# The gather table's matmuls move behind the first expert pair's gate products, and the second pair's token transposes behind its down products

## The chip, the cores and the metric

One core of a Trainium2 chip runs the whole kernel. The metric is the time of one execution on the device, in microseconds (us). Three runs of the kernel before are shown, and one more execution that the hardware profiler took; every row below is from that one.

## What is computed

One step of a decoder layer for 512 prompt tokens and 8 sample tokens (520 in all) that share the weights. After the projection, attention and short convolution, each token goes to two of 32 experts (two in the best of four groups), and the results are added with weights:

```python
h = x + jnp.concatenate([a, c], axis=-1) @ w_out
g = jnp.argmax(lg, axis=-1)                      # best group of four
top_v, top_i = lax.top_k(le_g, TOP_K_IN_GROUP)   # two of its eight experts
w_sel = jax.nn.softmax(top_v, axis=-1) * p_g
...
hid = jax.nn.silu(t @ wg) * (t @ wu)             # 1024 -> 256, every expert
acc = acc + cw[:, None] * (hid @ wd)             # 256 -> 1024
```

The kernel computes only the tokens that chose an expert. All is float32. An expert's weights are 3 MB (gate, up and down of 1 MB each), 96 MB for all 32.

## The kernel before, in words

**Stages.** Five token tiles (four of 128 prompt tokens, one of 8 sample tokens) go through projection, attention, output projection and router. Then come the experts in 16 pairs. An expert has 64 slots for tokens, so a pair fills one tile of 128 rows. (A second pass for experts with more than 64 tokens exists behind a flag; its body is no part of the change.)

**One pair.** On PE: `pair` (line 1115) multiplies the pair's tokens, transposed in `xgT`, with the gate and up weights, 32 matmuls in two halves of four k-steps; `turn_tokens` transposes the next pair's gathered rows `xg` in eight steps; `pair_down` transposes the hidden product in two steps and multiplies with the down weights. ScalarE takes the silu of the gate half, VectorE makes the hidden product (`hidden`), copies the next pair's transposed tokens into `xgT` in two halves with the norm's gain (`tokens`), and copies one half of the down result out (`result`). GpSimd issues an indirect DMA that gathers a pair's rows from `hn_rows` in DRAM (`gather`, line 2255) and one that scatters its results (`scatter`, line 2263). There are three slots for weights and tokens: pair `i` uses slot `i % 3`.

**Which rows to gather** stands in the table `tbl`. VectorE places every token; for each tile and choice there is an `in_slot` (token by slot, 0 or 1) and a `named` (token by pair, its number). `tabulate` (called for all four groups) multiplies the two in 20 matmul records (ten matmuls, two records each) into bank 3, and VectorE adds a constant to it into `tbl[:, 0]` (tokens to gather) and `tbl[:, 1]` (rows to scatter to), and once more into `last_token`. Before and after this VectorE makes the choice weights `w12` and `weigh_by`; `weigh` on PE multiplies `in_slot` with these, in another 20 records of one column, and its result is wanted by the last pair only.

**Pair 0 has no gather.** Its rows are picked by matmuls from the tiles in SBUF (`pick_rows`, line 1012) into banks 0 and 1; VectorE copies them by `tokens(0, ...)`. Pairs 1, 2 and 3 are gathered by the first three indirect DMAs, all issued as soon as the table is there; the fourth gather waits for pair 1's token transposes.

**Order.** Each engine's program is written out by hand, and waits are on named semaphores. Around the change PE has

```python
for b in range(len(GROUPS)):
    tabulate(b)
pair(0, 0, 1, True)
turn_tokens(1, 1, 16)
pair_down(0, 0, 1, True)
weigh()
with pe.Fori(0, 4) as j:          # pairs 1 to 12
    ...
    pair(i, s, turn, False)
    turn_tokens(i + 1, ...)
    pair_down(i, s, turn, False)
```

**Weights.** SyncE's queue issues the weight loads in one fixed order and waits for free slots as it goes: half the gate and up weights of pair 3 into slot 0 once half of pair 0's gate products are done (`pair_half`), the other half once all are (`gu_done` 1), pair 3's down weights after pair 0's down products (`dn_done` 1), then pair 4's gate and up weights into slot 1 after pair 1's gate products (`gu_done` 2), its down weights after `dn_done` 2, and so on. The weights of pairs 0, 1 and 2 are loaded before the experts begin.

Of the kernel before, what the change touches and what calls it, by code (L numbers as in the profile page):

```python
# [42 lines left out]
PAIRS = E // 2  # L43
# [8 lines left out]
AWAY = (1 << 12, 1 << 13)  # L52
# [74 lines left out]
def build(nc, x_prompt, x_sample, cache_k, cache_v, state_conv, g_norm_mix, w_in, g_q, g_k, w_conv, g_attn_out,  # L127
# [3 lines left out]
    with ctx:  # L131
        def sb(name, shape, dt=F32):
            return ctx.enter_context(nc.sbuf_tensor(name, shape, dt))

        def sem(name):
            return ctx.enter_context(nc.semaphore(name))
# [6 lines left out]
        bank = [ctx.enter_context(nc.psum_tensor(f"bank{i}", [P, 512], F32)) for i in range(8)]  # L143
# [129 lines left out]
        tbl = sb("tbl", [P, 2, PAIRS], U32)  # L273
# [22 lines left out]
        last_token, last_weight = st[:, 146:147], st[:, 147:148]  # L296
# [17 lines left out]
        S = {n: sem(n) for n in names}  # L314
# [26 lines left out]
        class Chain:  # L341
# [12 lines left out]
            def step(self, ins):  # L354
                self.need(self.put(ins))
# [9 lines left out]
        GROUPS = [(0, 2), (2, 3), (3, 4), (4, 5)]  # L365
# [39 lines left out]
        def placed(m, n):  # L405
            first = {0: 0, 1: 2, 2: 8, 3: 12, 4: 14} if n <= 2 else {0: 2, 1: 4, 2: 8, 3: 14, 4: 16}
            return first[m] + n
# [226 lines left out]
        def _(pe):  # L634
# [368 lines left out]
            def pick_rows(m, chunks):  # L1003

                n, t = TILES[ORDER[m]], ORDER[m]
                pe.wait_ge(S["slot_ready"], placed(m, 2))
                for k in chunks:
                    if m == 0 and k % 4 == 0:
                        pe.wait_ge(S["op_evac"], 4 * NT + (1 if k == 0 else 3))
                        pe.matmul(bank[k // 4][:, :], ones[:, 0:64].bitcast(BF16), bc(zero.bitcast(BF16), 1, 256, [P, 256, 2]),  # L1010
                                  start=True, stop=False)
                    last = pe.matmul(bank[k // 4][:, (k % 4) * P:(k % 4 + 1) * P], x[0:n, t, k * P:(k + 1) * P],  # L1012
                                     picked[m][0:n, :], start=False, stop=(m == NT and k % 4 == 3))
                    if m == NT and k % 4 == 3:
                        last.then_inc(S["xg_turned"], 1)


            def tabulate(b):

                if b == 0:  # L1020
                    pe.wait_ge(S["op_evac"], 4 * (NT + 1))
                for m in range(*GROUPS[b]):
                    for i in range(2):
                        pe.wait_ge(S["slot_ready"], placed(m, 3 + i))
                        last = pe.matmul(bank[3][:, 0:2 * PAIRS], in_slot[:, i, m, :], named[:, i * T5 + m, :, :],
                                         start=(m == 0 and i == 0), stop=(m == T5 - 1 and i == 1))
                if b == len(GROUPS) - 1:
                    last.then_inc(S["tbl_done"], 1)

            def weigh():  # L1030

                pe.wait_ge(S["tbl_ready"], 3)
                pe.wait_ge(S["count_read"], len(GROUPS))
                for m in range(T5):
                    for i in range(2):
                        last = pe.matmul(bank[7][:, 0:1], in_slot[:, i, m, :], weigh_by[:, i, m:m + 1],
                                         start=(m == 0 and i == 0), stop=(m == T5 - 1 and i == 1))
                last.then_inc(S["tbl_done"], 1)
# [69 lines left out]
            pick_rows(4, range(4))  # L1108
            pick_rows(3, range(4, 8))
            pick_rows(4, range(4, 8))  # L1110
            for b in range(len(GROUPS)):
                tabulate(b)


            def pair(i, s, turn, first, split=False):

# [18 lines left out]
            def turn_tokens(i, s, turn):  # L1135
                pe.wait_ge(xg_sem[s], turn)
                pe.wait_ge(S["xg_evac"], 2 * i)
                for k in range(KD):
                    last = pe.transpose(bank[k // 4][:, (k % 4) * P:(k % 4 + 1) * P], xg[s][:, k * P:(k + 1) * P], ident[:, :])  # L1139
                    if k % 4 == 3:  # L1140
                        last.then_inc(S["xg_turned"], 1)
# [19 lines left out]


            pair(0, 0, 1, True)
            turn_tokens(1, 1, 16)
            pair_down(0, 0, 1, True)
            weigh()
            with pe.Fori(0, 4) as j:
                for n, s in enumerate((1, 2, 0)):
                    i = 3 * j + 1 + n
                    turn = j + 1 + (1 if s == 0 else 0)  # L1170
                    pair(i, s, turn, False)
                    turn_tokens(i + 1, (s + 1) % 3, 16 * (j + 1) + (16 if s == 0 else 0))
                    pair_down(i, s, turn, False)
# [328 lines left out]
        def _(dve):  # L1502
            chain = Chain(dve, S["dve_link"])

            def tt(out, a, b, op):
                return dve.tensor_tensor(out, a, b, op)  # L1506
# [421 lines left out]
            def tokens(i, gain=gain_f):  # L1928

                if isinstance(i, int) and i == 0:  # L1930
                    dve.wait_ge(rows_moved[ORDER[NT]], 16)
                else:
                    dve.wait_ge(S["gu_done"], i)
                for g in range(2):
                    dve.wait_ge(S["xg_turned"], 2 * i + g + 1)
                    tt(xgT[:, 4 * g:4 * g + 4, :], bank[g][:, :].rearrange("p (a b) -> p a b", a=4),
                       bc(gain[:, 4 * g:4 * g + 4], 2, P, [P, 4, P]), ALU.mult).then_inc(S["xg_evac"], 1)
# [55 lines left out]
            dve.tensor_scalar(flag[:, :], gm_max, float(SL), None, ALU.is_gt).then_inc(S["flag_ready"], 1)  # L1993

            tokens(0, gains[:, 22:30])
            dve.wait_ge(S["tbl_done"], 1)
            for wd in range(2):
                dve.tensor_scalar(tbl[:, wd, :], bank[3][:, wd * PAIRS:(wd + 1) * PAIRS], float(AWAY[wd]), None, ALU.add)\
                    .then_inc(S["tbl_ready"], 1)
            dve.tensor_scalar(last_token, bank[3][:, PAIRS - 1:PAIRS], float(AWAY[0]), None, ALU.add)  # L2000
            lg = logits[:, :, 0:G]
            step(tt(eg, lg, bc(gm, 2, G, [P, T5, G]), ALU.subtract))
            dve.engine_nop().then_inc(S["r_sub"], 1)
# [13 lines left out]
            step(tt(w12[:, 0, :], dd, pg, ALU.mult))  # L2017
            step(tt(w12[:, 1, :], w12[:, 0, :], e2, ALU.mult))
            tt(weigh_by, in_pair[:, :, :, PAIRS - 1], w12, ALU.mult).then_inc(S["tbl_ready"], 1)

            def hidden(i, first):
                dve.wait_ge(S["silu_done"], i + 1)
# [72 lines left out]
            with dve.If(more > 0):  # L2095
# [22 lines left out]
                a, b = cum_a, cum_b  # L2118
                for sh in (1, 2, 4, 8, 16):
                    lstep(dve.tensor_copy(b[0:1, 0:sh], a[0:1, 0:sh]))  # L2120
                    lstep(tt(b[0:1, sh:E], a[0:1, sh:E], a[0:1, 0:E - sh], ALU.add))
                    a, b = b, a
# [29 lines left out]
        def _(pool):  # L2152
# [21 lines left out]
            for c in range(QK_CHUNKS):  # L2174
# [4 lines left out]
                for cc, t, w in todo:  # L2179
# [6 lines left out]
                    for a in range(2):  # L2186
                        b = 1 - a
# [65 lines left out]
            def gather(s, tokens):  # L2253

                pool.indirect_dma_start(xg[s], None, hn_rows, bass.IndirectOffsetOnAxis(tokens, 0),  # L2255
                                        bounds_check=TOK - 1, oob_is_err=False).then_inc(xg_sem[s], 16)
# [6 lines left out]
                pool.indirect_dma_start(results, bass.IndirectOffsetOnAxis(choices, 0), yo[s], None,  # L2263
                                        bounds_check=CHOICES - 1, oob_is_err=False).then_inc(res_sem[s], 16)

            pool.wait_ge(S["tbl_ready"], 1)
            for i in range(1, WSLOTS + 1):
                gather(i % 3, tbl[:, 0, i:i + 1])
            pool.wait_ge(S["tbl_ready"], 2)
            pool.wait_ge(S["scattered"], 16)  # L2270
            for i in range(PAIRS - 1):
                if i + 4 < PAIRS:
# [70 lines left out]
```

## Time and profile before

| | |
|---|---|
| median of 3 runs | 599.81 us (599.09 to 602.03) |
| the profiled execution | 603.15 us, its span 601.5 us |
| PE busy | 552.0 us, 92% |
| VectorE busy | 278.9 us, 46% |
| ScalarE busy | 168.3 us, 28% |
| GpSimd busy | 156.6 us, 26% |
| bytes moved by DMA | 163.48 MB, mean 272 GB/s |

The span is the time from the first to the last profiled instruction; the execution's own time is 1.65 us longer. Busy time of a matmul record is modelled for its end. `PEld` is PE's weight load, `SPq` is SyncE's queue, which only issues transfers. A granted clock of 1.00 is 2.4 GHz, 0.50 is 1.2 GHz. In a row of the timeline `x32` is a number of records merged, and the bracket at its end is the idle time before them with what ended it.

### The profile page before, as it was taken

What the parts mean: (1) busy time and instruction counts of PE and PEld (TensorE: products, weight loads), DVE (VectorE), ACT (ScalarE), POOL (GpSimd) and SP (SyncE); (2) the same over time, 40 slices, a digit from 0 to 9 for tenths busy, and PEclk for the clock granted to TensorE, in tenths of its full rate; (3) what the DMA queues carried; (4) which work ended last, traced back from release to release, by engine and by line L of the source; (5) the groups of instructions that cost most, each with busy time, mean ns of one, the idle gap of its engine ahead of it and who ended that gap; (6) DMA issues with size and microseconds to landing.
All of it is one profiled execution on the core that took longest, in us unless ns stands there. A gap on an engine that the chain in (4) does not pass through costs nothing.

```text
span 601.5 us, 8410 instructions
## 1 busy us (share of the span) xinstructions
PE 552.0 (92%) x2972; PEld 322.4 (54%) x2972; DVE 278.9 (46%) x694; ACT 168.3 (28%) x386; POOL 156.6 (26%) x187
## 2 busy tenths in 40 slices
PE   6999999999999989999999999999987878789993
PEld 4798899897675655553555944333332223233321
DVE  5887677978314899614458631111210111111245
ACT  7445343423302647622322210100110000000013
POOL 0488788410001187610000021121110111100003
PEclk9999999999999999999999798999998899999998
DMA  7990332589586920049805759999999999999856
GB/s 277 278 289 24 121 145 79 182 250 310 180 210 200 405 104 2 3 138 392 350 35 212 278 177 379 409 420 419 421 422 420 423 417 422 420 421 419 349 225 244
DMA packets 48199, 163.48 MB, mean 272 GB/s; under 512 B 8666, under 2 KB 22042, under 8 KB 36872
## 3 DMA queue, kind: packets, MB, share of 16 engines
q1 hardware_dynamic: 41344, 144.93, 64.1%
q0 software_dynamic: 6528, 17.01, 7.8%
q10 hardware_dynamic: 288, 1.05, 0.4%
q8 instruction: 21, 0.34, 0.2%
q14 instruction: 18, 0.15, 0.1%
HBM read 151.06 MB, written 19.76 MB: 284 GB/s over the span
## 4 chain that ended last, share of the span: by engine, by line
PE 47%; DMA 16%; SPq 11%; DVE 7%; issue 3%; POOL 3%; ACT 3%; DVEq 0%; POOLq 0%; ACTq 0%
PE bank L1129 10%; DMA ring<-in_w_up_dram 10%; PE bank L1061 9%; SPq L533 8%; PE bank L1156 4%; DMA x<-q_rows 3%; SPq L546 3%; DMA ring<-results 2%; PE bank L1012 2%; PE bank L831 2%; POOL ring L2188 2%; PE bank L926 2%; PE bank L809 2%; PE bank L832 2%; PE bank L836 2%
## 5 line engine op out<-in xcount | busy, mean ns | idle before, releaser
L1129 PE MATMUL bank<-ring,work 128*64 128x512 f32 x512 | 121.2, 629 | 18.3 <-DMA ring<-in_w_up_dram 18.3
L1129 PEld LDWEIGHTS bank<-ring,work 128*64 128x64 f32 x512 | 39.7, 144 | 96.5 <-issue 82.4
L1506 DVE TENSOR_TENSOR work<-work,bank 128x256 f32<-128x256 f32 x16 | 6.7, 421 | 135.1 <-ACT work L1441 135.1
L752 PE MATMUL bank<-split 128*128 128x384 f32 x192 | 66.1, 344 | 0.1
L1156 PE MATMUL bank<-ring,work 128*64 128x512 f32 x256 | 58.5, 598 | 7.6 <-ACT work L1445 7.6
L753 PE MATMUL bank<-split 128*128 128x384 f32 x192 | 64.3, 335 | 0.0
L2255 POOL DMA_INDIRECT work<-hn_rows,tbl x15 | 15.2, 1016 | 107.7 <-PE bank L1139 92.4
L1441 ACT ACTIVATE work<-bank 128x256 f32<-128x256 f32 x16 | 6.1, 384 | 131.1 <-PE bank L1129 131.1
L1061 PE MATMUL bank<-ring 128*128 128x512 f32 x96 | 42.6, 595 | 0.0
L2188 POOL TENSOR_TENSOR ring<-ring 128x192 f32<-128x192 f32 (+1 forms) x40 | 38.8, 989 | 7.9 <-DVEq L1601 6.8
L2263 POOL DMA_INDIRECT results<-work,tbl x15 | 15.0, 1001 | 99.0 <-DVE work L2033 99.0
L1506 DVE TENSOR_TENSOR split<-ring,split 128x768 fp32r<-128x768 f32 (+1 forms) x35 | 37.5, 1105 | 6.1 <-PE bank L739 6.0
L783 PE MATMUL bank<-split 128*128 128x384 f32 x192 | 37.8, 338 | 0.5 <-DVE split L1506 0.5
L752 PEld LDWEIGHTS bank<-split 128*128 128x128 f32 x192 | 36.1, 188 | 3.3 <-issue 2.4
L1156 PEld LDWEIGHTS bank<-ring,work 128*64 128x64 f32 x256 | 17.0, 136 | 38.8 <-issue 27.4
L1362 ACT ACTIVATE ring<-ring,st 128x512 f32<-128x512 f32 (+3 forms) x48 | 26.6, 554 | 37.6 <-DVE st L1680 37.5
L753 PEld LDWEIGHTS bank<-split 128*128 128x128 f32 x192 | 36.1, 188 | 0.0
L2033 DVE COPY work<-bank 128x512 f32<-128x512 f32 x15 | 10.4, 692 | 52.9 <-PE bank L1156 52.9
L783 PEld LDWEIGHTS bank<-split 128*128 128x128 f32 x192 | 33.4, 188 | 1.7 <-DVE split L1506 1.0
L1061 PEld LDWEIGHTS bank<-ring 128*128 128x128 f32 x96 | 17.8, 190 | 20.6 <-issue 20.6
L1915 DVE SCALAR_TENSOR_TENSOR x<-bank,st,x 128x512 f32<-128x512 f32 (+1 forms) x20 | 14.9, 747 | 25.9 <-PE bank L1061 25.2
L1241 ACT ACTIVATE split<-ring 128x768 fp32r<-128x768 f32 x32 | 25.1, 833 | 3.1 <-DMA ring<-in_w_in_dram 3.1
(277 smaller groups left out, 873.2 us busy)
## 6 DMA issues: line engine op xcount, KB each, us to landing
ring<-in_w_down_dram SPq DMA_DIRECT2D x32, 1024.0 KB
ring<-in_w_gate_dram SPq DMA_DIRECT2D x28, 1024.0 KB
ring<-in_w_up_dram SPq DMA_DIRECT2D x28, 1024.0 KB
ring<-in_w_in_dram SPq DMA_DIRECT2D x7, 1536.0 KB, 11.3
results<-work POOLq DMA_DIRECT2D x1, 4160.0 KB, 24.5
x<-in_x_prompt_dram SPq DMA_DIRECT2D x8, 512.0 KB, 15.7
ring<-in_w_out_dram SPq DMA_DIRECT2D x2, 2048.0 KB, 16.1
ring<-in_w_gate_dram SPq DMA_DIRECT2D x8, 512.0 KB, 20.6
```

Source lines behind the costliest of these rows:

```text
L533: sp.dma_start(gate_up[s][h][:, o, :, :], w[0, ds(e, 1)].rearrange("e (p k) f -> p (e k) f", p=P)).then_inc(gu_in[s], 16)
L546: sp.dma_start(down[s][h], w_down[0, ds(e, 1)].rearrange("e (p k) n -> p (e k) n", p=P)).then_inc(dn_in[s], 16)
L752: pe.matmul(bank[n % 3][:, 0:CW], xT_high[:, k, cols], w_high[c][:, k, :], start=(k == 0), stop=False)
L753: pe.matmul(bank[n % 3][:, 0:CW], xT_low[:, k, cols], w_high[c][:, k, :], start=False, stop=False)
L783: last = pe.matmul(bank[n % 3][:, 0:CW], xT_high[:, k, cols], w_low[c][:, k, :], start=False, stop=(k == KD - 1))
L1061: last = pe.matmul(bank[g][:, :], src, wout[g % 2][:, k, :], start=(k == rng[0]), stop=(k == rng[-1]))
L1129: last = pe.matmul(bank[2][64 * h:64 * h + 64, :], xgT[:, k, 64 * h:64 * h + 64], gate_up[s][h][:, :, k, :], start=(k == 0), stop=(k == KD ...
L1156: last = pe.matmul(bank[4 + j][64 * h:64 * h + 64, :], hT[:, c, 64 * h:64 * h + 64], down[s][h][:, c, j * 512:(j + 1) * 512], start=(c == ...
L1241: act.activation(w_high[c][:, 2 * i:2 * i + 2, :], wchunk[c][:, 2 * i:2 * i + 2, :], ACT.Copy)\
L1362: act.activation(buf, buf, ACT.Exp, bias=nmax[:, u % 4:u % 4 + 1], scale=-1.0, accum_out=den[:, u % 24:u % 24 + 1]).then_inc(S["exp_done"], 1)
L1506: return dve.tensor_tensor(out, a, b, op)
L2188: last = pool.tensor_tensor(sv[:, :, a * half:(a + 1) * half], zv[:, :, b * half:(b + 1) * half], bc(rope_g[2 * (cc // 2) + 1][0:w, t, a * ...
```

## The change

The four `tabulate` calls move from ahead of `pair(0, ...)` to behind it, and `turn_tokens(1, 1, 16)` moves from behind `pair(0, ...)` to behind `weigh()`. On VectorE the three writes from bank 3 (the table's two and `last_token`) move from ahead of the weighing chain to behind it. The semaphore `tbl_ready` is therefore counted in another order: `weigh` waits for 1, the gathers for 2, the scatters for 3.

```diff
--- before.py
+++ after.py
@@ -1029,7 +1029,7 @@
 
             def weigh():
 
-                pe.wait_ge(S["tbl_ready"], 3)
+                pe.wait_ge(S["tbl_ready"], 1)
                 pe.wait_ge(S["count_read"], len(GROUPS))
                 for m in range(T5):
                     for i in range(2):
@@ -1108,9 +1108,6 @@
             pick_rows(4, range(4))
             pick_rows(3, range(4, 8))
             pick_rows(4, range(4, 8))
-            for b in range(len(GROUPS)):
-                tabulate(b)
-
 
             def pair(i, s, turn, first, split=False):
 
@@ -1161,9 +1158,11 @@
 
 
             pair(0, 0, 1, True)
-            turn_tokens(1, 1, 16)
+            for b in range(len(GROUPS)):
+                tabulate(b)
             pair_down(0, 0, 1, True)
             weigh()
+            turn_tokens(1, 1, 16)
             with pe.Fori(0, 4) as j:
                 for n, s in enumerate((1, 2, 0)):
                     i = 3 * j + 1 + n
@@ -1993,11 +1992,6 @@
             dve.tensor_scalar(flag[:, :], gm_max, float(SL), None, ALU.is_gt).then_inc(S["flag_ready"], 1)
 
             tokens(0, gains[:, 22:30])
-            dve.wait_ge(S["tbl_done"], 1)
-            for wd in range(2):
-                dve.tensor_scalar(tbl[:, wd, :], bank[3][:, wd * PAIRS:(wd + 1) * PAIRS], float(AWAY[wd]), None, ALU.add)\
-                    .then_inc(S["tbl_ready"], 1)
-            dve.tensor_scalar(last_token, bank[3][:, PAIRS - 1:PAIRS], float(AWAY[0]), None, ALU.add)
             lg = logits[:, :, 0:G]
             step(tt(eg, lg, bc(gm, 2, G, [P, T5, G]), ALU.subtract))
             dve.engine_nop().then_inc(S["r_sub"], 1)
@@ -2017,6 +2011,12 @@
             step(tt(w12[:, 0, :], dd, pg, ALU.mult))
             step(tt(w12[:, 1, :], w12[:, 0, :], e2, ALU.mult))
             tt(weigh_by, in_pair[:, :, :, PAIRS - 1], w12, ALU.mult).then_inc(S["tbl_ready"], 1)
+
+            dve.wait_ge(S["tbl_done"], 1)
+            for wd in range(2):
+                dve.tensor_scalar(tbl[:, wd, :], bank[3][:, wd * PAIRS:(wd + 1) * PAIRS], float(AWAY[wd]), None, ALU.add)\
+                    .then_inc(S["tbl_ready"], 1)
+            dve.tensor_scalar(last_token, bank[3][:, PAIRS - 1:PAIRS], float(AWAY[0]), None, ALU.add)
 
             def hidden(i, first):
                 dve.wait_ge(S["silu_done"], i + 1)
@@ -2263,10 +2263,10 @@
                 pool.indirect_dma_start(results, bass.IndirectOffsetOnAxis(choices, 0), yo[s], None,
                                         bounds_check=CHOICES - 1, oob_is_err=False).then_inc(res_sem[s], 16)
 
-            pool.wait_ge(S["tbl_ready"], 1)
+            pool.wait_ge(S["tbl_ready"], 2)
             for i in range(1, WSLOTS + 1):
                 gather(i % 3, tbl[:, 0, i:i + 1])
-            pool.wait_ge(S["tbl_ready"], 2)
+            pool.wait_ge(S["tbl_ready"], 3)
             pool.wait_ge(S["scattered"], 16)
             for i in range(PAIRS - 1):
                 if i + 4 < PAIRS:
```

PE's instructions behind the last picked row of pair 0. L1025 is `tabulate`, L1129 the gate products, L1139 the token transposes, L1147 and L1156 the two parts of `pair_down`, L1036 `weigh`. Before:

```order
L1025 MATMUL bank<-work 128x32 [waits slot_ready,op_evac]
L1025 MATMUL bank<-work 128x32 [waits slot_ready] x9
L1129 MATMUL bank<-ring,work 64x512 [waits gate_up_loaded0,xg_evac]
L1129 MATMUL bank<-ring,work 64x512 x7
L1129 MATMUL bank<-ring,work 64x512 [waits xg_evac]
L1129 MATMUL bank<-ring,work 64x512 x7
L1139 MATMUL bank<-ident,work 128x128 [waits xg_evac,xg_in1]
L1139 MATMUL bank<-ident,work 128x128 x7
L1147 MATMUL bank<-ident,work 128x128 [waits act_done,down_loaded0]
L1147 MATMUL bank<-ident,work 128x128
L1156 MATMUL bank<-ring,work 64x512 [waits ht_evac]
L1156 MATMUL bank<-ring,work 64x512 x7
```

And after the change, where line numbers behind 1110 are three less (L1129 is L1126, and so on); the first half of the gate products now follows the picked rows, and this piece begins with the second half:

```order
L1126 MATMUL bank<-ring,work 64x512 [waits xg_evac]
L1126 MATMUL bank<-ring,work 64x512 x7
L1025 MATMUL bank<-work 128x32 [waits slot_ready,op_evac]
L1025 MATMUL bank<-work 128x32 [waits slot_ready] x9
L1144 MATMUL bank<-ident,work 128x128 [waits act_done,down_loaded0]
L1144 MATMUL bank<-ident,work 128x128
L1153 MATMUL bank<-ring,work 64x512 [waits ht_evac]
L1153 MATMUL bank<-ring,work 64x512 x7
L1036 MATMUL bank<-st,work 128x1 [waits count_read,tbl_ready]
L1036 MATMUL bank<-st,work 128x1 x9
L1136 MATMUL bank<-ident,work 128x128 [waits xg_evac,xg_in1]
L1136 MATMUL bank<-ident,work 128x128 x7
```

The two `tabulate` rows (ten matmuls) went from ahead of the gate rows to behind them, and the two transpose rows went from behind the gates to behind `weigh`.

VectorE's instructions from pair 0's second token copy on. L1998 and L2000 are the three writes from bank 3, L1506 is a helper for all two-operand steps, L2033 the copy of the down result. Before:

```order
L1506 TENSOR_TENSOR work<-bank,gains 128x512 [waits xg_turned]
L1998 TENSOR_SCALAR tbl<-bank 128x16 [waits tbl_done]
L1998 TENSOR_SCALAR tbl<-bank 128x16
L2000 TENSOR_SCALAR st<-bank 128x1
L1506 TENSOR_TENSOR rt<-logits,rt 128x20
...
L1506 TENSOR_TENSOR st<-work,st 128x10 [waits dve_link]
L1506 TENSOR_TENSOR work<-work,bank 128x256 [waits silu_done]
L1506 TENSOR_TENSOR work<-bank,gain_f 128x512 [waits xg_turned,gu_done]
L1506 TENSOR_TENSOR work<-bank,gain_f 128x512 [waits xg_turned]
L2033 COPY work<-bank 128x512 [waits dn_done]
```

And now (line numbers behind 1110 differ a little here too):

```order
L1505 TENSOR_TENSOR work<-bank,gains 128x512 [waits xg_turned]
L1505 TENSOR_TENSOR rt<-logits,rt 128x20
...
L1505 TENSOR_TENSOR st<-work,st 128x10 [waits dve_link]
L2017 TENSOR_SCALAR tbl<-bank 128x16 [waits tbl_done]
L2017 TENSOR_SCALAR tbl<-bank 128x16
L2019 TENSOR_SCALAR st<-bank 128x1
L1505 TENSOR_TENSOR work<-work,bank 128x256 [waits silu_done]
L1505 TENSOR_TENSOR work<-bank,gain_f 128x512 [waits xg_turned,gu_done]
L1505 TENSOR_TENSOR work<-bank,gain_f 128x512 [waits xg_turned]
```

The three writes from bank 3 now stand between the last step of the weighing chain and pair 0's hidden product.

## Rows read from the trace of the kernel before

**Rows 1.** The page: DMA share in 40 slices, and the chain's shares by engine.
```profile
DMA  7990332589586920049805759999999999999856
...
PE 47%; DMA 16%; SPq 11%; DVE 7%; issue 3%; POOL 3%; ACT 3%; DVEq 0%; POOLq 0%; ACTq 0%
```

**Rows 2.** Stretches: engines' busy us (instructions), granted clock, DMA share, GB/s.
```profile
343.00:351.00 8.00, 8.00 (x62) 6.24 (x62) 3.82 (x20) 1.55 (x3) 1.21 (x2) 0.99 0.00 2
...
372.00:374.00 2.00, 1.52 (x13) 1.07 (x14) 1.53 (x3) 0.77 (x2) 0.18 (x1) 1.00 0.64 184
...
374.00:560.00 186.00, 161.39 (x742) 59.57 (x744) 28.50 (x50) 16.97 (x37) 23.98 (x24) 0.96 1.01 419
```

**Rows 3.** Waits of PE, 374 to 560 us: us in total, times, longest.
```profile
PE bank L1129 <- DMA ring<-in_w_up_dram: 18.3, 8, 4.4
```

**Rows 4.** Timeline of SyncE's queue: start us, us, what is issued.
```profile
351.95 0.33 SPq L541 DMA_DIRECT2D ring<-in_w_gate_dram  x1
...
355.38 0.33 SPq L541 DMA_DIRECT2D ring<-in_w_gate_dram  x1
...
372.05 0.33 SPq L533 DMA_DIRECT2D ring<-in_w_gate_dram  x1
```

**Rows 5.** Timeline, PE and VectorE, 344 to 372 us: start us, us, instruction.
```profile
344.49 0.69 DVE L1506 TENSOR_TENSOR work<-bank,gains 128x512 f32<-128x512 f32 x1 [1.30 <-PE bank L1012]
...
346.01 2.32 PE L1025 MATMUL bank<-work 128*128 128x32 f32 x20
...
346.21 0.69 DVE L1506 TENSOR_TENSOR work<-bank,gains 128x512 f32<-128x512 f32 x1 [1.02 <-PE bank L1012]
...
348.25 7.09 PE L1129 MATMUL bank<-ring,work 128*64 128x512 f32 x32
...
355.27 1.09 PE L1139 MATMUL bank<-ident,work 128*128 128x128 f32 x8
...
355.87 0.42 DVE L1506 TENSOR_TENSOR work<-work,bank 128x256 f32<-128x256 f32 x1 [4.85 <-ACT work L1441]
...
356.20 1.28 DVE L1506 TENSOR_TENSOR work<-bank,gain_f 128x512 f32<-128x512 f32 x2
...
356.43 0.41 PE L1147 MATMUL bank<-ident,work 128*128 128x128 f32 x2
...
357.32 3.65 PE L1156 MATMUL bank<-ring,work 128*64 128x512 f32 x16 [0.47 <-ACT work L1445]
...
360.90 2.39 PE L1036 MATMUL bank<-st,work 128*128 128x1 f32 x20
...
363.22 8.78 PE L1129 MATMUL bank<-ring,work 128*64 128x512 f32 x32
```

**Rows 6.** Timeline of VectorE: the table's writes, and the weighing's last step.
```profile
348.36 0.26 DVE L1998 TENSOR_SCALAR tbl<-bank 128x16 uint32<-128x16 f32 x2 [1.46 <-PE bank L1025]
...
350.85 0.17 DVE L1506 TENSOR_TENSOR st<-work,st 128x10 f32<-128x10 f32 x1
```

**Rows 7.** The first gather in the timeline, and the third by its line.
```profile
349.49 1.11 POOL L2255 DMA_INDIRECT work<-hn_rows,tbl  x1 [14.69 <-DVE tbl L1998]
...
L2255 POOL DMA_INDIRECT work<-hn_rows,tbl x1: 991/991/991, 352.2 to 352.2; - x1
...
DMA to landing us min/median/max: 8.1/8.1/8.1
```

**Rows 8.** All gathers (line 2255): from issue to landing, where the trace tells it.
```profile
DMA to landing us min/median/max: 8.0/8.2/9.9
```

**Rows 9.** The clock: a stretch at half of it, and work at both.
```profile
333.62 2.95 PE L1012 MATMUL bank<-work,x 128*128 128x128 f32 x22
339.93 3.56 PE L1012 MATMUL bank<-rt,x 128*128 128x128 f32 x16
...
364.00:367.00 3.00, 3.00 (x8) 0.74 (x7) 0.00 (x0) 0.00 (x0) 0.00 (x0) 0.50 1.03 418
...
377.41 7.04 PE L1129 MATMUL bank<-ring,work 128*64 128x512 f32 x32
```

## The prediction

> **What bounds the kernel now.** I read the page first. The 16 DMA engines are full for the last two fifths of the span, but the chain that ended last gives more of itself to PE (47%) than to them (16%) [rows 1]. Such shares are means over unlike stages, so I went on to the table of stretches [rows 2]: from 343 to 351 us the DMA engines stand still (0.00), in 372 to 374 they are partly idle (0.64), and from 374 to 560 they are full without a break (1.01, 419 GB/s). After 374 the kernel is a stream of expert weights: PE waits 18.3 us in eight waits, the longest 4.4, for a gate or up load [rows 3]. Whatever moves the start of this unbroken stream moves the end of the kernel; what is gained ahead of it and does not reach it is lost.
>
> What starts it? The queue of SyncE [rows 4]: slot 0 is refilled by halves at 351.95 (half of pair 0's gate products) and 355.38 (all of them), its down weights behind pair 0's down products, and the next load, the gates of experts 8 and 9 for slot 1, is issued at 372.05, as soon as pair 1's gate products on PE end (363.22 + 8.78 = 372.00 [rows 5]). The queue had just run dry then, which is the idle piece of 372 to 374. So **the end of pair 1's gate products sets the start of the stream**, and I follow the change to that instant. Against an error in this: the loads behind it come in a fixed number, and nothing between 374 and 560 is idle, so a shift there should arrive at the end whole.
>
> **The change, part by part.** The times that follow are of the profiled execution, which took 603.15 us with a span of 601.5; the median of the three runs is 599.81, so 3.34 lower. I take the shift from the trace and add it to the median.
>
> 1. *Tabulate leaves the place ahead of the first gate products.* It is 20 matmul records, 346.01 to 348.33; pair 0's gates start at 348.25 [rows 5]. Their inputs are ready without it: the first half of the tokens leaves VectorE at 344.49 + 0.69 = 345.18, the second at 346.21 + 0.69 = 346.90, and the second is wanted only half of 7.09 us into the products. The gates start 2.24 earlier, at 346.01, and end at 353.10. The refills of slot 0 at 351.95 and 355.38 come 2.24 earlier too. On the end this is worth nothing by itself: slot 0's bytes were all moved before 372.05 in any case, and now the queue would run dry some 2 us sooner.
>
> 2. *Tabulate stands behind the gates, in the place that pair 1's token transposes had.* It ends at 353.03 + 2.32 = 355.35. Before, the eight transposes (1.09 us from 355.27) filled PE's wait for the hidden product, whose transposes could start at 356.43. Now VectorE has three writes (the table's two and the last pair's tokens) ahead of the hidden product. The first two took 0.26 from 348.36, 0.03 behind tabulate's end [rows 6]; I count 0.35 for all three, so they run from 355.38 to 355.73, the product (0.42) ends at about 356.15, and its transposes start at 356.25. The down products (0.89 behind that, 3.65 long) end at 360.8 instead of 360.97. Of the 2.24 us gained, 0.2 is left. The weighing chain of VectorE that now stands ahead of the table writes began behind them and ended at 350.85 + 0.17 = 351.02 [rows 6], so 2.5 us; it has the time from 346.90 to 355.38: free. The removed wait for the third count of `tbl_ready` in weigh costs and gives nothing.
>
> 3. *Weigh* (2.39 us, from 0.07 before the end of the down products) ends at about 363.1, and *only then* come the token transposes. They, VectorE's copy and the gates are now a chain: four transposes (0.55), a copy (0.64, half of 1.28) and some 0.1 of hand-over [rows 5], so 1.3 us from the first transpose to the first gate matmul. Were nothing else late, pair 1's gates would start at 364.4 rather than 363.22: **1.2 us later**.
>
> 4. *The gathers* are what is late. The first is issued 1.13 behind the first table write (348.36, 349.49), the third at 352.2 [rows 7]. The table is written 7.02 later, so the first is issued at 356.5 and the third at 359.2. Before, the DMA engines were empty when the first one went out; now it meets slot 0's refills, which start 2.24 sooner and whose 4 MB are then still under way. How long does it take? The trace gives both ends. Below: the first gather went out at 349.49 and the transposes of its rows ran at 355.27 without a wait for it, so at most 5.8 us in an empty queue. Above: gathers whose landing the trace tells took 8.0 to 9.9 us, median 8.2 [rows 8], and these went out under load; one of them is the third of these very gathers, at 352.2, when the refills had just begun: 8.1 [rows 7]. I take 8.2, as the new issue is under load from its first instant: landed at 364.7. The ends give 362.3 and 366.4. With 364.7, the transposes start 1.6 us behind the end of weigh, and pair 1's gates at 364.7 + 1.3 = 366.0, against 363.22: **+2.8 us**. The Trainium skill, "DMA: Bandwidth & Descriptors", section on the anatomy of one DMA on the SWDGE path, fits such a transfer as 2.0 us plus bytes over 436 GB/s: at most 512 KB here, so an estimate of 3.2 us, and a landing near 359.7. By that page the gather would be hidden and the sum would be the +1.2 of step 3; the 8.0 to 9.9 of this trace speak against it.
>
> 5. *Queues moved past.* On GpSimd the fourth gather waits for the same transposes and moves behind them, to about 367. The first scatter waits behind it and for VectorE's copy of the down products, which is itself queued behind pair 1's tokens now. The gathered rows and the scatter's buffer are wanted again in pair 3 at the earliest, two pairs of more than 10 us each later: free. SyncE's queue has the same waits in the same order.
>
> 6. *The clock.* The granted clock was 0.50 from 364 to 367 (1.2 of 2.4 GHz), right after the weigh matmuls, and so pair 1's gates took 8.78 us where the next ones took 7.04 [rows 5, 9]: 1.74 us. Now weigh is followed by a wait of 1.6 and light transposes, so I see no reason for the fall to go away and keep its price as it was: 0. There is a second such stretch now, 353.0 to 357.15: tabulate, two waits and two transposes. If the clock falls there, down products and weigh run slow. The fall above cost 1.74 on products; weight loads at half clock go at 0.22 us each instead of 0.134 (16 in 3.56, 22 in 2.95 [rows 9]), so 20 of weigh lose up to 1.8. Weigh would then end between 364.8 and 366.6, against 364.7 for the gather: mostly hidden behind it. Ends 0 and +1.9; I take 0.3, near the row that shows the gather covering it.
>
> Sum to the end of pair 1's gates: +2.8 + 0.3 = **+3.1 us**. The stream starts that much later and the end follows: 603.15 + 3.1 = 606.25 for an execution like the profiled one, 599.81 + 3.1 = **602.9** for the median.
>
> **Rivals.**
> *A. Not slower: the earlier start of the stream decides.* The first refill goes out 2.24 earlier; if the stream behind it has no hole, the kernel ends 2.24 earlier: 597.6. It decides only if pair 1's gates end before the queue runs dry, at about 370. For it: the DMA engines are the bound afterwards. Against: the hole at 372 to 374 is there already [rows 2] and ends with the load at 372.05 [rows 4], and the gates cannot end before 364.4 + 7.04 = 371.4. Chance 0.04.
> *B. The gather is hidden behind down and weigh* (it lands by 363.1, so in 6.6 us or less). Then +1.2: 601.0, or without any fall of the clock 1.74 less, 599.3. For it: an empty queue gave 5.8 or less. Against: the 8.0 to 9.9 under load. Chance 0.20.
> *C. It is worse than the row of gathers says*: three gathers in a row into full queues land the first at 9.9 (366.4, gates at 367.7, +4.5), or the clock's second fall is paid in full (+1.9), or both: +4.5 to +6.4, about 604.9. Chance 0.26.
> The forecast itself has 0.50. That the change does not do what it says cannot be: the order of PE is fixed and the inputs of the gates are there.
>
> **How the numbers follow.** A measurement can tell about 0.5%, 3.0 us, from no change. The forecast lies at +3.1 with about 1 us to either side, so 0.26 of its 0.50 counts as slower and 0.24 as the same. B is the same. C is slower except for 0.02. A's price of -2.24 is short of 3.0, but I give 0.03 of it to faster, since its size is not sure, and 0.01 to the same. Slower 0.50, same 0.47, faster 0.03. The range goes from 599.9 (B with a part of the clock's 1.74 back) to 606.0 (C, both its prices but for the last 0.2).
>
> **What would show it.** In the changed profile: pair 0's gates near 346; tabulate right behind them; the first gather issued near 356.5; a wait of PE between weigh and the token transposes whose releaser is the gather (1 to 2 us); pair 1's gates from about 366 to 374.8; the slot 1 load at that instant; DMA idle from about 370 to 375. If PE has no such wait, B holds. If DMA has no hole there, A holds and my reading of the bound is wrong. If the end moves by less than the slot 1 load does, the stream is not rigid, and the sentence on the whole shift arriving at the end is wrong.

## The result, and the profile after

The changed kernel takes 602.25 us in the median of 19 runs (598.65 to 604.33), the kernel before 599.98 us in 19 (595.32 to 603.26). The ratio is 1.005 with a 95% interval of 1.0032 to 1.0068: **slower by 3.0 us**, 1.9 to 4.1. The execution that was profiled has a span of 598.6 us, less than the one of before, for two reasons that lie beside the change. The clock stayed up during the picked rows (sixteen of their matmul records took 2.03 us, against 3.56), so that this stage ended 4.0 us earlier. And the stream of weights was 1.7 us shorter for the same loads: from the slot 1 load to the last gates but one 182.7 us, against 184.4. The one of before is the unusual one here: the traces of five more kernels below whose queue runs dry ahead of this load have 182.4 to 183.0, and why it is longer no run shows. Single spans are therefore not compared below; distances within one trace are, and the ratios.

The timeline of the changed kernel, PE, VectorE and GpSimd, from the last picked rows on, answers to [rows 5 to 7]:

```profile
341.14 1.06 PE L1012 MATMUL bank<-wr,x 128*128 128x128 f32 x8
...
342.29 1.29 DVE L1505 TENSOR_TENSOR work<-bank,gains 128x512 f32<-128x512 f32 x2 [1.16 <-DMA hn_rows<-work]
...
343.04 7.09 PE L1126 MATMUL bank<-ring,work 128*64 128x512 f32 x32 [0.84 <-DVE work L1505]
...
350.06 2.42 PE L1025 MATMUL bank<-work 128*128 128x32 f32 x20
...
352.51 0.26 DVE L2017 TENSOR_SCALAR tbl<-bank 128x16 uint32<-128x16 f32 x2 [6.58 <-PE bank L1025]
...
353.31 0.41 PE L1144 MATMUL bank<-ident,work 128*128 128x128 f32 x2 [0.83 <-DVE work L1505]
353.64 1.12 POOL L2255 DMA_INDIRECT work<-hn_rows,tbl  x1 [19.60 <-DVE tbl L2017]
...
354.19 5.35 PE L1153 MATMUL bank<-ring,work 128*64 128x512 f32 x16 [0.47 <-ACT work L1444]
...
359.47 2.39 PE L1036 MATMUL bank<-st,work 128*128 128x1 f32 x20
...
361.72 1.93 PE L1136 MATMUL bank<-ident,work 128*128 128x128 f32 x8
362.91 1.48 DVE L1505 TENSOR_TENSOR work<-bank,gain_f 128x512 f32<-128x512 f32 x2 [9.75 <-PE bank L1136]
363.73 7.78 PE L1126 MATMUL bank<-ring,work 128*64 128x512 f32 x32
```

The order is the predicted one. Pair 1's gates come 20.69 us after pair 0's, 5.72 more than before (14.97). Of this, 2.1 lie between pair 0's gates and the hidden product's transposes: tabulate and a wait behind it take 3.25 us there, where the token transposes took 1.16; this part is what tabulate gave up ahead of pair 0's gates. The down products took 5.35 us instead of 3.65, which is 1.7. And 2.0 are the token transposes behind weigh, with VectorE's copy: 361.72 to 363.73, uncovered now, the transposes themselves at 1.93 instead of 1.09. PE has no wait between weigh and the transposes. The gather is just in time: its landing, by its line, was

```profile
DMA to landing us min/median/max: 7.8/7.8/7.8
```

behind 353.64, so at 361.4, 0.3 us before the transposes start. The stretches of the changed kernel (busy us by engine, granted clock, DMA share, GB/s) show two of them at half clock (1.2 GHz) and the hole in DMA, to be held against [rows 2, 9]:

```profile
355.00:358.00 3.00, 3.00 (x10) 0.90 (x8) 0.00 (x0) 0.00 (x0) 2.01 (x2) 0.50 1.01 401
362.00:365.00 3.00, 2.92 (x12) 1.79 (x12) 2.00 (x4) 0.00 (x0) 0.49 (x1) 0.50 1.00 415
370.00:372.00 2.00, 2.00 (x13) 0.85 (x10) 0.03 (x1) 0.38 (x1) 0.00 (x0) 1.00 0.00 0
```

And SyncE's queue, as [rows 4]:

```profile
346.73 0.33 SPq L541 DMA_DIRECT2D ring<-in_w_gate_dram  x1
...
350.17 0.33 SPq L541 DMA_DIRECT2D ring<-in_w_gate_dram  x1
...
371.55 0.33 SPq L533 DMA_DIRECT2D ring<-in_w_gate_dram  x1
```

**A measure for what follows.** The stage of the picked rows varies by some 4 us between executions of one kernel, so I count from its last matmul. In the kernel before this is the row

```profile
345.11 1.06 PE L1012 MATMUL bank<-wr,x 128*128 128x128 f32 x8
```

which ends at 346.17, and the slot 1 load is issued at 372.05: a **path** of 25.88 us. In the changed kernel it is 342.20 to 371.55, 29.35: **3.47 us longer**, against 3.0 (1.9 to 4.1) in the time. The first refill of slot 0 goes out 5.78 us behind that point before, and 4.53 in the change.

### The profile page after: what moved, and what is told of

Same layout as the page of the kernel before. It is cut to its first block, busy times and chain, and to the rows that moved or that the text cites. A ratio compares the mean times of both kernels' runs of the same rounds, so it can differ in the third digit from the quotient of the medians.

```text
span 598.6 us, 8410 instructions
## 1 busy us (share of the span) xinstructions
PE 548.7 (92%) x2972; PEld 319.9 (53%) x2972; DVE 277.9 (46%) x694; ACT 168.2 (28%) x386; POOL 157.0 (26%) x187
## 4 chain that ended last, share of the span: by engine, by line
PE 53%; DMA 14%; SPq 11%; DVE 6%; issue 3%; ACT 3%; POOL 1%; DVEq 0%; POOLq 0%; ACTq 0%
PE bank L1126 10%; DMA ring<-in_w_up_dram 10%; PE bank L1061 9%; SPq L533 7%; PE bank L1153 4%; PE bank L783 4%; PE bank L752 3%; PE bank L753 3%; SPq L546 3%; DMA ring<-results 2%; PE bank L831 2%; PE bank L926 2%; PE bank L809 2%; PE bank L832 2%; PE bank L836 2%
## 5 line engine op out<-in xcount | busy, mean ns | idle before, releaser
L1126 PE MATMUL bank<-ring,work 128*64 128x512 f32 x512 | 119.3, 620 | 18.7 <-DMA ring<-in_w_up_dram 17.8
L1126 PEld LDWEIGHTS bank<-ring,work 128*64 128x64 f32 x512 | 39.4, 143 | 95.6 <-issue 80.5
L2033 DVE COPY work<-bank 128x512 f32<-128x512 f32 x15 | 10.4, 691 | 49.3 <-PE bank L1153 49.3
## 6 DMA issues: line engine op xcount, KB each, us to landing
ring<-in_w_out_dram SPq DMA_DIRECT2D x2, 2048.0 KB, 15.6
```

The source lines that it names most:

```text
L1126: last = pe.matmul(bank[2][64 * h:64 * h + 64, :], xgT[:, k, 64 * h:64 * h + 64], gate_up[s][h][:, :, k, :], start=(k == 0), stop=(k == KD ...
```

## The experiments

Theory: the end of pair 1's gate products starts the unbroken stream of loads. In the change, the path to it is longer by the uncovered transposes and copy, by the late gather, and by the clock. Rivals: the gathers alone; the clock alone; the start of the slot 1 load does not matter.

### The token transposes alone

```diff
-            turn_tokens(1, 1, 16)
             pair_down(0, 0, 1, True)
             weigh()
+            turn_tokens(1, 1, 16)
```

(in the kernel before; tabulate stays where it was)

> The kernel before with one part of the change: pair 1's token transposes stand behind weigh; tabulate and VectorE's table writes stay ahead of pair 0's gate products, so the gathers go out as early as before. My theory (the end of pair 1's gate products starts the stream of loads, and whatever lengthens the path to it costs its length): transposes, copy and hand-over lose their cover, 1.3 us, up to 1.7 more if the clock stays low longer behind weigh: +1 to +3 us on the time, 0.2 to 0.5 per cent. Rival 1 (the late gathers alone make the change slow): 0. Rival 2 (the stretch of tabulate and waits behind the gate products, with the clock falling in it, alone makes it slow): 0.

Ratio 1.0014 (0.9989 to 1.0038), +0.8 us. The path is 27.36 us, 1.48 longer:

```profile
362.64 1.07 PE L1139 MATMUL bank<-ident,work 128*128 128x128 f32 x8
363.38 1.29 DVE L1506 TENSOR_TENSOR work<-bank,gain_f 128x512 f32<-128x512 f32 x2 [7.61 <-PE bank L1139]
...
364.20 8.78 PE L1129 MATMUL bank<-ring,work 128*64 128x512 f32 x32 [0.49 <-DVE work L1506]
```

From the transposes' start to the gates' start it is 1.56 us (I had 1.3). The gates took 8.78, as before. The path shows the theory's term; in the time, it can't be told from none.

### Tokens ahead of weigh, in the changed kernel

```diff
             pair_down(0, 0, 1, True)
-            weigh()
             turn_tokens(1, 1, 16)
+            weigh()
```

> The changed kernel, with pair 1's token transposes ahead of weigh instead of behind it, so that weigh covers VectorE's copy but not the gather any more. If the gather lands about 8 us behind its issue, PE waits for it behind the down products for some 1 to 3.5 us, and pair 1's gates start at landing + 1.1 + 2.4, about 1 to 2 us later than in the changed kernel: 1.007 to 1.010 of the kernel before. If the gather lands within 4 to 5 us of its issue (rival: gathers are not late), PE does not wait and the time is 1 us less than the changed kernel's: about 1.002 to 1.004.

Ratio 1.0085 (1.0051 to 1.0119), +5.1 us, within what was expected; path 32.06, 6.18 longer. PE waits for the gather behind the down products, though these were slow:

```profile
357.19 5.06 PE L1153 MATMUL bank<-ring,work 128*64 128x512 f32 x16 [0.47 <-ACT work L1444]
...
364.58 1.09 PE L1136 MATMUL bank<-ident,work 128*128 128x128 f32 x8 [2.34 <-DMA work<-hn_rows,tbl]
```

In the change weigh lies over this wait, and that is why it has none. The rival that the gathers are not late falls.

### Weigh off the path

```diff
+            for i in range(1, 4):
+                s = i % 3
+                pair(i, s, i // 3 + 1, False)
+                turn_tokens(i + 1, (s + 1) % 3, 16 * (i // 3 + 1))
+                if i == 1:
+                    weigh()
+                pair_down(i, s, i // 3 + 1, False)
```

(and the loop over pairs 4 to 12 behind it; VectorE reads weigh's result ahead of pair 1's down result). Once in the changed kernel, and twice in the kernel before.

> The changed kernel, with weigh behind pair 1's gate products and token transposes (off the path to the stream's start); pair 1 to 3 are written out for it ahead of PE's loop. If the gathers are a bound of their own, taking 2.4 us away from PE does not show whole: PE waits 1 to 3 us for the gather ahead of the token transposes, and the time is about 1.5 us less than the changed kernel's, 1.001 to 1.004 of before. If they are not, the whole 2.4 us and what the clock fell behind weigh come back: 0.996 to 1.000.

> The kernel before, with weigh moved likewise and nothing else of the change. By my theory all of weigh (2.4 us) comes off the path to the start of the stream, and with it the fall of the clock behind it where it happened (1.7): 2.4 to 4.1 us less, 0.993 to 0.996. By the rival that the stream's start is not what sets the end: no difference.

In the changed kernel: 0.9999 (0.9973 to 1.0024). This lies below the 1.001 to 1.004 that I expected if the gathers are a bound of their own, and at the edge of what I had put down for the other case; the interval reaches into both, so that only the trace tells them apart. The path is 26.70, 2.65 less than the change's and still 0.82 more than before. The gather is the bound now, PE waits 1.55 us for it:

```profile
356.44 1.12 POOL L2261 DMA_INDIRECT work<-hn_rows,tbl  x1 [21.94 <-DVE tbl L2023]
...
356.99 5.24 PE L1153 MATMUL bank<-ring,work 128*64 128x512 f32 x16 [0.47 <-ACT work L1450]
...
363.78 1.09 PE L1136 MATMUL bank<-ident,work 128*128 128x128 f32 x8 [1.55 <-DMA work<-hn_rows,tbl]
```

In the kernel before: 0.9984 (0.9959 to 1.0008) and, again,

> The kernel before with weigh later, again. If the queue that no longer runs dry is what limits it (only the hole of 0.7 us comes in), 0.998 to 0.999; if the whole 4.2 us by which the slot 1 load comes earlier counts, 0.993.

0.9959 (0.9930 to 0.9987): 1.0 and 2.5 us less. The first misses the 0.993 to 0.996 that my theory gave; the second lies between its two expectations and its interval reaches both, so it does not decide between them. The path is 21.70 and 21.71, **4.2 us shorter**, of which the time got between a quarter and six tenths. So the theory has an end: a shift of the slot 1 load does not arrive whole when it goes the other way. The stretches show a reason for at least a part of it. In the first of the two:

```profile
366.00:372.00 6.00, 5.53 (x40) 3.92 (x42) 1.78 (x4) 0.76 (x2) 1.02 (x1) 1.00 1.02 428
372.00:374.00 2.00, 2.00 (x12) 0.72 (x10) 0.44 (x1) 0.38 (x1) 0.00 (x0) 1.00 1.00 414
```

The slot 1 load was issued at 365.99, when slot 0's refill was still under way; it queued, and the hole (0.72 us of full DMA in [rows 2]) is filled. Past this point, as I read it, the first refill sets the stream, and weigh's removal does not move that one (5.77 behind the last picked row). The hole accounts for 0.7 of the gain by the engines' share, and for 1.1 by the bytes (184 of 419 GB/s over 2 us [rows 2]). That is about all of the first run's 1.0; the rest of the second run's 2.5, 1.4 to 1.8, I can't assign.

### An empty queue for the gathers

```diff
-            sp.wait_ge(S["pair_half"], 1)
-            half_gates((6, 7), 0, 0, gu_in[0])
             sp.wait_ge(S["gu_done"], 1)
-            half_gates((6, 7), 0, 1, gu_in[0])
             sp.wait_ge(S["dn_done"], 1)
+            half_gates((6, 7), 0, 0, gu_in[0])
+            half_gates((6, 7), 0, 1, gu_in[0])
```

(in the changed kernel)

> The changed kernel, but SyncE issues all four halves of slot 0's refill only once pair 0's down products are done, so that the gathers meet empty DMA queues. If it is the refills that make the gathers slow (mine), the first gather lands within 5.8 us of its issue, before weigh ends; PE shows no wait for it. If a gather takes 8 us by itself (rival), it lands as late as in the changed kernel. The time says little of that: 6 MB that went out 10 us earlier now go out behind the down products, need 15 us, and leave no hole before the slot 1 load, so I expect 1 to 2 us more than the changed kernel, 1.006 to 1.010.

The first gather's landing, by its line:

```profile
DMA to landing us min/median/max: 3.6/3.6/3.6
```

3.6 us instead of 7.8, and PE has no wait for it. So the refills are what makes this gather slow. The Trainium skill, "DMA: Bandwidth & Descriptors", section on the anatomy of one DMA on the SWDGE path, fits 2.0 us plus bytes over 436 GB/s, an estimate of 3.2 us at most for this transfer. The empty queue's 3.6 is 0.4 above that, the 7.8 behind the refills more than twice as long. The time is 1.0128 (1.0078 to 1.0179, from four runs), +7.7 us, more than expected, though the path is only 1.09 longer. The first refill goes out 16.19 us behind the last picked row, 10.41 later than before:

```profile
360.35 0.33 SPq L541 DMA_DIRECT2D ring<-in_w_gate_dram  x1
```

From some 2 us behind this row on DMA stays busy (0.90 or more in every 2 us, also at the slot 1 load); less the hole (0.7) the delay is 9.7. Three gathers now run ahead of the refill instead of beside it; at 512 KB each at most they are at most 3.8 us of the stream's 419 GB/s, so 5.9 to 9.7 is an estimate for the shift, around the 7.7. This agrees with the first refill as the other bound, seen from its other side.

### The clock kept up behind tabulate

```diff
                 tabulate(b)
+            keep_warm(6, bank[6])
             pair_down(0, 0, 1, True)
```

(in the changed kernel; the six matmuls compute nothing that is used)

> The changed kernel with six more matmuls of 128 columns behind tabulate, in PE's wait for the hidden product; they compute nothing that is used. If they keep the clock up, the down products take 3.65 instead of over 5 us. If clock and gather cover each other (mine), the gather then ends the wait instead, about 1 us of PE's time goes into waiting for it, and the time is that of the changed kernel less 0.5 us at most: 1.003 to 1.006. If the clock alone makes the change slow (rival), 1.5 us or more come back: 1.000 to 1.003. If the clock falls all the same, nothing changes.

Ratio 1.0053 (1.0025 to 1.0080), as the change. In this trace:

```profile
354.97 3.65 PE L1153 MATMUL bank<-ring,work 128*64 128x512 f32 x16 [0.47 <-ACT work L1445]
...
358.55 2.39 PE L1036 MATMUL bank<-st,work 128*128 128x1 f32 x20
...
362.02 1.97 PE L1136 MATMUL bank<-ident,work 128*128 128x128 f32 x8 [1.08 <-DMA work<-hn_rows,tbl]
...
364.07 7.74 PE L1126 MATMUL bank<-ring,work 128*64 128x512 f32 x32
```

The down products ran at 3.65, weigh ended 1.1 us before the transposes, which waited for the gather, and the path is 29.36, that of the change (29.35) to 0.01. **Clock and gather cover each other**: take the clock's fall away, and the gather ends the wait at the same instant. The rival that the clock alone makes the change slow falls by this path; the time's interval begins at 1.0025 and so just overlaps the 1.000 to 1.003 of that rival. That the change's clock stays up in all executions of this kernel is not known; one was traced.

### Tabulate between the halves of pair 0's gate products

```diff
                     if k == KD // 2:
+                        if first:
+                            for b in range(len(GROUPS)):
+                                tabulate(b)
                         pe.wait_ge(S["xg_evac"], 2 * i + 2)
```

(in place of tabulate behind the gates), twice: with weigh behind pair 1's gate products as above, run two times, and with weigh in its place.

> The changed kernel with tabulate between the two halves of pair 0's gate products, weigh and token transposes as in the change. The gathers are issued 3.5 us earlier than in the changed kernel and should be landed when weigh ends, and the stretch of light work behind the gates is gone. What is left of the change's cost is the uncovered transposes and copy (1.3 us) and the clock behind weigh: slot 1 load 26 to 27.4 us behind the last picked row, 0 to 1.5 us later than before: 1.000 to 1.003. If late gathers and the first fall of the clock cost nothing in the change, this one is as slow as it: 1.005.

> The changed kernel with tabulate between the two halves of pair 0's gate products, and weigh behind pair 1's gate products. The first refill still goes out 2.2 us earlier than before, the gathers only 1.2 us later than before, and pair 1's gate products end about 23.6 us behind the last picked row (25.9 before), which is when the queue runs dry (23.9). By what the last four runs showed (below the point where the queue runs dry, the first refill sets the stream, above it the slot 1 load), both the 0.7 us hole and 2.2 us of the early refill come in: 3 us less than before, 0.995. If the start of the slot 1 load alone were what counts: 2.3 less, 0.996. If neither: 1.000.

> The same kernel as tabulate between the halves with weigh later, again, since its interval (0.9942 to 1.0000) just touches no change. If the early refill and the filled hole are real, 0.995 to 0.998 again, and the two intervals together exclude 1; if it was chance, 0.999 to 1.001.

With weigh in its place: 1.0032 (1.0002 to 1.0063), +1.9 us, path 27.28, 1.40 longer. The first gather goes out at 352.71 and lands 6.2 us later, PE has no wait for it, and the down products take 3.65; what is left is what the transposes alone had cost (1.48). The rival of the gathers alone falls with it, by the path: the ratio by itself does not part this kernel from the change (1.0050). So of the change's 3.47, 1.40 are the lost cover, and 2.07 belong to tabulate behind the gates: the late gather and the clock, which cover each other, and a wait of 0.9 us at the start of pair 0's gates, which the trace of the change has and this one has not (step 2 of the next section):

```profile
352.71 1.12 POOL L2256 DMA_INDIRECT work<-hn_rows,tbl  x1 [18.51 <-DVE tbl L2018]
...
357.10 3.65 PE L1156 MATMUL bank<-ring,work 128*64 128x512 f32 x16 [0.47 <-ACT work L1445]
...
362.94 1.28 PE L1139 MATMUL bank<-ident,work 128*128 128x128 f32 x8
```

With weigh later: 0.9971 (0.9942 to 1.0000) and 0.9953 (0.9926 to 0.9980), **1.7 and 2.8 us less than before**: faster than the change in both runs, and faster than the kernel before by the second (the first interval just touches no change). The path is 24.24 (24.40 in the second), the first refill 3.62 behind the last picked row. I had expected 2.9 from the refill's 2.2 and the hole's 0.7. The stretches of the first run show where some of it stays:

```profile
352.00:354.00 2.00, 1.31 (x8) 0.14 (x2) 0.17 (x1) 0.38 (x1) 1.39 (x3) 1.00 0.87 279
354.00:356.00 2.00, 1.13 (x6) 0.55 (x8) 0.25 (x1) 0.38 (x1) 0.62 (x1) 1.00 0.89 307
...
372.00:374.00 2.00, 1.95 (x6) 0.71 (x8) 0.00 (x0) 0.00 (x1) 0.00 (x0) 0.50 1.00 420
```

The hole at 372 is gone, but the second half of the refill waits for the second half of the gates (353.35), and DMA is not quite full from 352 to 356. Whether this version or weigh moved alone is the faster is not settled: their intervals overlap.

### All of them in one table

| kernel | path, us | against before | first refill, us | ratio | in us of 600 |
|---|---|---|---|---|---|
| before | 25.88 | | 5.78 | 1 | |
| the change | 29.35 | +3.47 | 4.53 | 1.0050 | +3.0 |
| tokens alone | 27.36 | +1.48 | 5.77 | 1.0014 | +0.8 |
| tokens ahead of weigh | 32.06 | +6.18 | 3.62 | 1.0085 | +5.1 |
| change, weigh later | 26.70 | +0.82 | 3.62 | 0.9999 | -0.1 |
| clock kept up | 29.36 | +3.48 | 4.63 | 1.0053 | +3.2 |
| tabulate between, weigh in place | 27.28 | +1.40 | 3.63 | 1.0032 | +1.9 |
| tabulate between, weigh later | 24.24, 24.40 | -1.6, -1.5 | 3.62 | 0.9971, 0.9953 | -1.7, -2.8 |
| before, weigh later | 21.70, 21.71 | -4.2 | 5.77, 5.78 | 0.9984, 0.9959 | -1.0, -2.5 |
| refills late | 26.97 | +1.09 | 16.19 | 1.0128 | +7.7 |

Each path is from one trace. In the rows where the queue runs dry ahead of the slot 1 load (all with a path over 25, but for the last), the time follows the path to about 1 us: it is 0.3 to 1.1 less in five of the six changed kernels and 0.5 more in the sixth. The rival that the start of the slot 1 load does not matter falls by these. In the other rows the time does not follow the path. It goes rather with the first refill, but loosely: weigh moved alone leaves the refill where it was and still gained 1.0 and 2.5.

## Why the prediction was right

The predicted shift was +3.1 us and the measured one is +3.0; the range and the direction hold. The bound, the lost cover and the kind of every part are as predicted. That the two numbers lie this close is in part luck. Five terms of the sum were off: 1.0 for a late start of pair 0's gates was not in it, the clock cost 1.7 in the down products instead of 0.3, the transposes and the copy took 2.0 instead of 1.3, pair 1's gates were 1.0 faster, and the wait of 1.6 for the gather was not there. These nearly cancel: the +3.1 for the path became +3.5. By the steps:

1. *The bound.* Right, with a limit that it did not state. The end of pair 1's gate products starts the stream, and a delay there arrives whole to about 1 us. A gain there does not, once the queue no longer runs dry. Rival A named this condition, but only as a way in which the change might gain.
2. *The gates start 2.24 earlier.* Half right. The step said that their inputs are ready. But the program makes the first copy of pair 0's tokens wait also for the last store to `hn_rows` (`dve.wait_ge(rows_moved[ORDER[NT]], 16)` in `tokens`), and 1.16 us of VectorE's wait name it. Tabulate had covered this, as a trace of the kernel before with weigh later shows: VectorE waits for this store, and PE goes on with tabulate:

```profile
343.48 0.69 DVE L1512 TENSOR_TENSOR work<-bank,gains 128x512 f32<-128x512 f32 x1 [1.90 <-DMA hn_rows<-work]
...
344.12 2.32 PE L1025 MATMUL bank<-work 128*128 128x32 f32 x20
```

Where the clock stays up in the picked rows, as in the traces of the change and of the clock kept up, PE then waits 0.84 and 0.93 us without tabulate. Where it falls there, as in the traces of tokens ahead of weigh and of the change with weigh later, PE does not wait. The wait was not in the sum. How often it occurs is not known; without it the path of the change would be some 0.9 shorter, an estimate from these rows.
3. *The 2.24 shrink to 0.2 at the end of the down products.* Right in kind: PE waits 0.83 us for the hidden product behind tabulate. At full clock the down products would have ended at 357.8, 15.6 behind the last picked row, against 14.8 before: with the 1.0 us of the step above it is 0.8 later instead of 0.2 earlier.
4. *The uncovered transposes and copy, +1.3.* Measured alone: 1.56 us from the first transpose to the gates, 1.40 to 1.48 on the path.
5. *The gather, 8.2 us under load.* 7.8 in the change, 3.6 in an empty queue. The choice between the ends was right, and so was its reason. In the six other traces in which the first gather goes out behind the refill or its first half it took 6.2 to 8.4. But PE does not wait for it in the traced execution, because of the next step.
6. *The clock, 0 to 1.9, taken as 0.3.* Mis-sized as an event, right as a sum. The fall behind tabulate was there in the traces of the change, of tokens ahead of weigh, of the change with weigh later and of the refills late, four of the four in which tabulate stands behind the gates with nothing added, and cost the down products 1.2 to 1.7 us. That it would be "mostly hidden behind" the gather is what the run with the clock kept up shows: 0.01 us of difference in the path.

The fall that the step kept at its price moved: it lay over the transposes as well (1.93 instead of 1.09), and pair 1's gates took 7.78 instead of 8.78.

Of the rivals, B (gather hidden, +1.2) has its sign in this trace, no wait of PE, and yet not its time: what hid the gather was that everything else had become as late. By the prediction's own sign (no such wait) B would hold; the sign does not tell the two apart. A is excluded by the hole of DMA at 370 to 372. Of C's two prices neither was added on top: no first gather took 9.9, and the second fall of the clock was paid, 1.7, in place of the wait for the gather.

## What to carry to other kernels

When the end is a saturated stream, find the two instants that can start it, the first issue and the last issue that meets an empty queue, and ask of a change which of them it moves; a gain at the later one counts only down to where the queue no longer runs dry. A piece of work that is moved off the front of a path has covered something, so look up what the next instruction's waits were really waiting for, not only the one that the trace names last. Work of low priority that sits on the path (here weigh, wanted by the last pair only) is the better thing to move: moved alone it gave 1.0 and 2.5 us, the first of these within the noise.

## What the runs showed of the hardware that was not expected

A gather by an indirect DMA of one tile took 3.6 us to land with empty DMA queues and 7.8 behind eight weight loads of 512 KB, though its own issue on GpSimd took 1.1 us in both. It varies: with four loads ahead of it and four behind, three traces have 6.2, 8.3 and 8.4. And the clock fell to half although PE had hardly been idle: before the fall at about 355 us in the change it did tabulate (2.42 us), two transposes and 1.3 us of waits, and before the one at about 364 in the kernel before it did weigh (2.39 us) without a gap. With twelve more records in the wait behind tabulate (1.58 us) it stayed up over the down products in the one execution that was traced.
